# Attention in a hybrid block: where the softmax is scaled, and which side of P V is stationary

## Chip, cores and metric

One core of one Trainium2 chip. The metric is the device time of one execution in microseconds (us), the median of three runs.

## The reference, cut to what matters

The kernel computes one layer of a hybrid encoder block in float32: RMS norm, one input projection, two head groups, output projection, SwiGLU feed-forward. The change touches the first head group alone, a banded softmax attention over 1024 tokens with 8 heads of width 64:

```
q = rms_norm(q, q_g); k = rms_norm(k, k_g)
scores = einsum('bcqhd,bckhd->bchqk', qc, kb) * (Dh ** -0.5)
scores = where(valid, scores + bias, -1e30)
p = softmax(scores, axis=-1)
out = einsum('bchqk,bckhd->bcqhd', p, vb)
```

Each chunk of 64 queries sees its own and the 8 chunks before it. The second head group is a gated delta rule, whose input is ready before attention starts and whose work follows attention.

## The kernel before, in words

The program is one list of instructions for each engine, tied by counting semaphores. TensorE runs the input projection (L336), then attention, then the delta rule (L1737 to L1875), then the output projection (L347) and the feed-forward (L1916, L1941), with no gap planned between them.

**Attention.** Work is cut into NV = 32 units: 4 pairs of heads times 8 query tiles of 128 tokens. The tiles of a pair come in the order TILE_ORDER = (0, 7, 1, 6, 2, 5, 3, 4), so that their numbers of key tiles nt are 1, 5, 2, 5, 3, 5, 4, 5, in all 30 key tiles a pair, or 60 blocks of 128x128 for the two heads (s = 0, 1). For one unit v:

- `att_scores` (TensorE, L1685 to L1696): for each key tile and head one matmul, stationary the query columns of that head (64 partitions), moving 128 key columns. The two heads sit in different halves of the rows.
- L1550 (VectorE): adds the bias, takes the maximum, writes SX. `att_exp` (ScalarE, L821 to L825): exp in place with the row sum. L1564 (VectorE): the reciprocal of the two row sums.
- L732 (GpSimd): multiplies each SX, 128 queries x nt*128 keys, by the reciprocal of its row. It is the only work of GpSimd in this stage.
- `att_turn` (TensorE, L1698 to L1714): one transpose per block, so that keys come to the partitions. It waits for the scaled SX, and for the copies of the unit before (one PSUM region). L1555 (VectorE, head 0) and L1073, L1076 (ScalarE, head 1 and the fifth key tiles) copy the turned blocks to PT, which has two buffers.
- `att_pv` (TensorE, L1716 to L1727): the output comes turned, 64 head columns on the partitions. Stationary is V (128 keys x 64 columns), moving is PT (128 keys x 128 queries); head 0 writes partitions 0 to 63 and head 1 partitions 64 to 127 of the same PSUM columns, alternately.
- L1560 (VectorE): copies the 128x128 result over the queries in PROJ and counts `ao`.

A f32 matmul of this kernel leaves two records, a transpose one. The order on TensorE is written out by hand:

```
for v in range(NV):
    if v + 2 < NV:
        att_scores(pe, v + 2)
    att_turn(pe, v)
    if v >= 1:
        att_pv(pe, v - 1)
att_pv(pe, NV - 1)
```

VectorE takes in its turn v: bias of v, PT copy of v - 2, output copy of v - 3, reciprocal of v. ScalarE takes exp of v, then the PT copies of v - 2. Scores have one PSUM buffer, so `att_scores(v)` waits for the bias of v - 1. `att_pv(v)` waits for the output copy of v - 1. After the last unit TensorE issues the first step of the delta rule (L1737).

Of the kernel before, what the change touches and what calls it, by code (L numbers as in the profile page):

```python
# [15 lines left out]
F32 = mybir.dt.float32  # L16
F32R = mybir.dt.float32r
ACT = mybir.ActivationFunctionType
# [3 lines left out]
P = 128  # L22
# [115 lines left out]
def hymba_block(nc, x, units, gain_mix, gain_q, gain_k, bias_rev, gain_att, conv_w, a_log, dt_bias,  # L138
                gain_dn, gain_ffn, w_gate, w_up, w_down, bias_ext, bias_rows, kept, hidden, down_t, out):
    with ExitStack() as ctx:  # L140
# [3 lines left out]
        def sem(name):  # L144
            return ctx.enter_context(nc.semaphore(name))
# [46 lines left out]

        att_layout = [("pad_att", [P, 5, NHD, P], F32),
                      ("BIAS", [P, 6, KEYS], F32),
                      ("SX", [P, 2 * UNITS, KEYS], F32), ("PT", [P, 2, 2 * KEYS], F32)]
        dn_two = ["NL", "KB", "VBD", "IN", "QD", "KD", "UT", "TT"]
        dn_one = ["KS", "EX", "DD", "BR", "PP", "WT", "VNEW", "OSQ", "ORS", "STATE"]

# [8 lines left out]
            [("S324", [P, 3, 2, 4, HALF], F32R), ("WR", [P, 4, 2, HALF], F32R)],  # L207
            [("pad_s", [P, 2, 2, 4, HALF], F32), ("UVD", [P, 2, 4, HALF], F32)])
        ctx.enter_context(nc.sbuf_tensor("region1", [P, 2 * KT * T], F32))
        _, BIAS, SX, PT = att  # L210
        DG, DB, KS, EX, DD, BR, PP, WT, VNEW, OSQ, ORS, STATE, NL, KB, VBD, IN, QD, KD, UT, TT = dna
        WO = outs[0]
        S324, WR = ffn1
# [137 lines left out]
        def add_rows(dve, t, bank):  # L351
# [3 lines left out]

        J = {n: sem("side_" + n) for n in ("sq", "split", "mm", "free", "rs", "normed", "q_gain", "ones")}

        A = {n: sem("att_" + n) for n in  # L360
             ("gt_turned", "masked", "scores", "biased", "prob", "turned", "pt0", "pt1", "pv", "inv", "scaled", "ao",
              "sq", "sums", "ln", "rs", "mix")}

        G = {n: sem("gate_" + n) for n in ("in", "act", "dve", "cum")}
# [28 lines left out]
            first = 8 * s * P  # L393
            return slice(first, first + unit_of(v)[2] * P)

        PV_COLS = slice(28 * P, 29 * P)

        def main(v):
            return min(unit_of(v)[2], 4)
# [23 lines left out]
        def turned(v, first, n):  # L423
            return PT[:, v % 2, first * P:(first + n) * P]
# [46 lines left out]
        with nc.Block() as block:  # L471
# [205 lines left out]
            def _(pool):  # L677
# [48 lines left out]
                pool.wait_ge(J["normed"], 16 + FREE0)  # L726
                pool.wait_ge(J["free"], Z0 + FREE0)
                dn_pool_first(pool, (None, 0))
                for v in range(NV):
                    pool.wait_ge(A["inv"], v + 1)  # L730
                    for s in range(2):
                        pool.tensor_scalar(sx(v, s), sx(v, s), stat(row_inv, v, s), None, ALU.mult).then_inc(A["scaled"], 1)  # L732
                for m in range(NT):
                    dn_pool(pool, (None, m))
                    if m < NT - 1:
# [251 lines left out]
            def _(act):  # L987
# [75 lines left out]
                        act.activation(proj_banks(at((i, off))), bank_pair(slot_of((i, off)), 4),  # L1063
                                       ACT.Silu).then_inc(banks_free, 1)

                for v in range(NV + 2):
                    if v < NV:
                        for s in range(2):
                            att_exp(act, v, s)
                    if v >= 2:  # L1070
                        w = v - 2
                        att_copy(act, w, 1)
                        act.activation(turned(w, 4, main(w)), ps_cols[:, turned_cols(w, 1)], ACT.Copy).then_inc(A["pt1"], 1)  # L1073
                        if tail(w):
                            att_copy(act, w, 2)
                            act.activation(turned(w, 8, 2), ps_cols[:, 24 * P:26 * P], ACT.Copy).then_inc(A["pt1"], 1)  # L1076
# [369 lines left out]
            def _(dve):  # L1446
# [15 lines left out]
                        norm_lo(dve, "inp", m - 1, (HT[:, 0, :, :], HT[:, 1, :, :]), 0)  # L1462
                dve.wait_ge(small_in, 9 * 16)
                dve.wait_ge(consts, 2)
                dve.tensor_copy(ones_r[:, :], ones[:, :]).then_inc(J["ones"], 1)
                dve.tensor_copy(ones_pair_r[:, :], ones_pair[:, :]).then_inc(J["ones"], 1)

                dve.wait_ge(A["gt_turned"], 1)
                dve.tensor_copy(gates[:, :, :], ps[:, 2, 0:NT * 8].rearrange("p (m c) -> p m c", c=8)).then_inc(G["in"], 1)
# [12 lines left out]
                                         in1=alog_row[:, :].unsqueeze(1).to_broadcast([P, NT, NHD]),  # L1482
                                         op0=ALU.mult, op1=ALU.mult).then_inc(G["dve"], 1)

                dve.tensor_scalar(gq_col[:, :], gq_col[:, :], float(DHA) ** -0.5, None, ALU.mult).then_inc(J["q_gain"], 1)
                dve.wait_ge(J["q_gain"], 1)
                def attention_qk(t, gain):
                    side_split(dve, t, t)
                    side_norm(dve, back(t, 1), back(t, 1), gain[:, 0:1])
# [46 lines left out]
                for v in range(NV + 3):  # L1536
                    if v < NV:
                        pair, qb, nt, kb0 = unit_of(v)
                        two = bias_of(pair)
                        if v % NT == 0:  # L1540
                            dve.wait_ge(bias_in[pair], 16)


                            dve.memset(two[CHUNK:P, :, 0:CHUNK], NEG).then_inc(A["masked"], 1)
                            dve.memset(two[0:CHUNK, :, KEYS - CHUNK:KEYS], NEG).then_inc(A["masked"], 1)
                            dve.wait_ge(A["masked"], 2 * pair + 2)
                        for s in range(2):
                            dve.wait_ge(A["scores"], 2 * v + s + 1)
                            ge(dve, A["turned"], turned_count(v - UNITS + 1, -1) if v >= UNITS else 0)
                            dve.tensor_tensor_reduce(sx(v, s), ps_cols[:, score_cols(v, s)], two[:, s, (BAND - nt) * P:KEYS],  # L1550
                                                     -1.0, 3.0e38, ALU.add, ALU.min, stat(neg_max, v, s)).then_inc(A["biased"], 1)
                    if 2 <= v < NV + 2:
                        w = v - 2
                        att_copy(dve, w, 0)
                        dve.tensor_copy(turned(w, 0, main(w)), ps_cols[:, turned_cols(w, 0)]).then_inc(A["pt0"], 1)  # L1555
                    if v >= 3:
                        w = v - 3
                        pair, qb, nt, kb0 = unit_of(w)
                        dve.wait_ge(A["pv"], w + 1)
                        dve.tensor_copy(PROJ[:, Q0 + pair, qb * P:(qb + 1) * P], ps_cols[:, PV_COLS]).then_inc(A["ao"], 1)  # L1560
                    if v < NV:
                        i = 2 * (v % UNITS)
                        dve.wait_ge(A["prob"], 2 * v + 2)
                        dve.reciprocal(row_inv[:, i:i + 2], row_sum[:, i:i + 2]).then_inc(A["inv"], 1)  # L1564

                dve.wait_ge(A["ao"], NPAIR * NT + AO0)
# [130 lines left out]

            def att_turn(pe, v):  # L1698
                for s in range(2):
                    pe.wait_ge(A["scaled"], 2 * v + s + 1)  # L1700
                    if v >= 1:
                        if s == 0:
                            pe.wait_ge(A["pt0"], v)
                        else:
                            pe.wait_ge(A["pt1"], copied_count(v - 1, 1))
                    for j in range(main(v)):
                        first = turned_cols(v, s).start + j * P
                        mm = pe.transpose(ps_cols[:, first:first + P], sx(v, s)[:, j * P:(j + 1) * P], ident[:, :])  # L1708
                    mm.then_inc(A["turned"], 1)
                if tail(v):  # L1710
                    ge(pe, A["pt1"], copied_count(v, 0))
                    for s in range(2):
                        mm = pe.transpose(ps_cols[:, (24 + s) * P:(25 + s) * P], sx(v, s)[:, 4 * P:5 * P], ident[:, :])
                    mm.then_inc(A["turned"], 1)  # L1714

            def att_pv(pe, v):  # L1716

                pair, qb, nt, kb0 = unit_of(v)
                pe.wait_ge(A["pt0"], v + 1)
                pe.wait_ge(A["pt1"], copied_count(v + 1, 0))  # L1720
                pe.wait_ge(A["ao"], v + AO0)
                for j in range(nt):
                    for s in range(2):
                        first = (kb0 + j) * P + s * DHA
                        mm = pe.matmul(ps_cols[s * DHA:(s + 1) * DHA, PV_COLS], PROJ[:, V0 + pair, first:first + DHA],  # L1725
                                       turned(v, 4 * s + j if j < 4 else 8 + s, 1), start=(j == 0), stop=(j == nt - 1))
                mm.then_inc(A["pv"], 1)  # L1727

            def dn_pe_rows(pe, t):

# [231 lines left out]
            def _(pe):  # L1962
# [19 lines left out]
                    mm = pe.transpose(ps[:, 2, m * 8:(m + 1) * 8], GT[0:8, m * P:(m + 1) * P], ident[0:8, 0:8])  # L1982
                mm.then_inc(A["gt_turned"], 1)
                pe.wait_ge(consts, 2)
                pe.wait_ge(J["ones"], 2)
                with pe.Fori(0, 4) as i:
                    for off in (1, 2):
                        project(pe, (i, off))
# [24 lines left out]
                for v in range(NV):  # L2013
                    if v + 2 < NV:
                        att_scores(pe, v + 2)
                    att_turn(pe, v)
                    if v >= 1:
                        att_pv(pe, v - 1)
                att_pv(pe, NV - 1)

                pe.wait_ge(A["biased"], 2 * NV)
                pe.wait_ge(A["pt0"], NV)
# [106 lines left out]
```

## Time and profile before

| | |
|---|---|
| median of three runs | 1472.6 us (1470.2 to 1473.73) |
| the profiled execution | 1473.59 us, its span 1471.9 us |
| granted TensorE clock, mean | 0.987 |
| attention, first score matmul to first L1737 | 371.78 to 480.46 us |
| TensorE matmul / weight load busy | 1392.5 / 1165.8 us |
| GpSimd busy, of it L732 | 798.1 / 93.8 us |

Instructions are grouped by line, engine, operation and shape. PE is TensorE's matmul, PEld its weight load, which overlaps it. Of a matmul, the tile named first behind the arrow is the moving side and the second the stationary one. Matmuls are pipelined: a record lasts about 0.27 us, while the next one starts much sooner. So the cost of a group of n records is read from the start of one group to the start of the next, or inside a group as (its length less one record's) divided by n - 1.

### The profile page before, as it was taken

How to read it: one execution, taken by the hardware profiler on the slowest of the kernel's cores; microseconds unless marked ns; L12 is line 12 of the kernel's file. 1: busy time of each engine (PE TensorE's matmuls, PEld its weight loads, DVE VectorE, ACT ScalarE, POOL GpSimd, SP SyncE). 2: the span in 40 equal slices, each digit the busy share in tenths (PEclk: the TensorE clock that was granted, in tenths of full speed). 3: DMA queues.
4: the chain of work that ended last, by engine and by line, in shares of the span. 5: the costliest groups of instructions: out<-in, count | busy, mean ns of one | idle time of the engine just before them, and what ended most of it. 6: DMA issues, size and time to landing. Idle time of an engine off the chain costs nothing.

```text
span 1471.9 us, 20648 instructions
## 1 busy us (share of the span) xinstructions
PE 1392.5 (95%) x7678; PEld 1165.8 (79%) x7678; DVE 760.9 (52%) x1142; ACT 588.7 (40%) x956; POOL 798.1 (54%) x582
## 2 busy tenths in 40 slices
PE   5999999999899789999999869999999999999999
PEld 5888888888677578888888657888888888878887
DVE  5222145540566466777535855555555555734652
ACT  5455247720565243243322423333333333444441
POOL 6223332221899535533211858887878877655542
PEclk9999999999999899999999988999999999999999
DMA  5311111110200002002121124444444444787664
GB/s 187 116 43 43 43 43 43 43 52 24 83 2 2 0 1 73 0 0 100 34 110 63 38 77 173 165 165 165 164 165 165 164 157 148 266 306 234 197 192 153
DMA packets 45321, 154.52 MB, mean 105 GB/s; under 512 B 5800, under 2 KB 5808, under 8 KB 38200
## 3 DMA queue, kind: packets, MB, share of 16 engines
q1 hardware_dynamic: 43888, 149.74, 28.9%
q10 hardware_dynamic: 1352, 3.70, 0.7%
q8 instruction: 51, 0.84, 0.2%
q14 instruction: 30, 0.25, 0.1%
HBM read 113.29 MB, written 42.75 MB: 106 GB/s over the span
## 4 chain that ended last, share of the span: by engine, by line
PE 78%; DVE 8%; ACT 5%; issue 3%; POOL 3%; DMA 3%; ACTq 0%; SPq 0%; DVEq 0%; POOLq 0%
PE ps L1916 25%; PE ps L336 20%; PE ps L1941 11%; PE ps L347 5%; PE ps L1825 2%; PE ps L1867 2%; PE ps L1693 2%; PE ps L1725 2%; POOL SX L732 1%; PE ps L1861 1%; DMA RAB<-down_t 1%; PE ps L1708 1%; DVE TT L1285 1%; PE ps L1748 1%; PE ps L1674 1%
## 5 line engine op out<-in xcount | busy, mean ns | idle before, releaser
L336 PE MATMUL ps<-HT,SPLIT 128*128 128x512 f32 (+1 forms) x1488 | 326.0, 379 | 0.3 <-POOL SPLIT L288 0.3
L336 PEld LDWEIGHTS ps<-HT,SPLIT 128*128 128x128 f32 x1488 | 267.9, 190 | 51.0 <-POOL SPLIT L288 0.3
L1941 PE MATMUL ps<-S,HI 128*128 128x512 f32 x616 | 189.8, 389 | 1.9 <-POOL S L783 1.9
L783 POOL TENSOR_TENSOR S<-RAB,S 128x512 fp32r<-128x512 f32 x77 | 108.8, 1418 | 92.8 <-ACT S L970 92.5
L286 POOL CAST SPLIT<-RAW 128x1024 fp32r<-128x1024 f32 x31 | 32.8, 1057 | 231.0 <-PE ps L336 125.9
L1941 PEld LDWEIGHTS ps<-S,HI 128*128 128x128 f32 x616 | 115.5, 188 | 26.4 <-issue 2.3
L1916 PE MATMUL ps<-HI,WR 128*128 128x512 f32 x360 | 117.8, 397 | 7.7 <-ACT UV L935 4.2
L1916 PE MATMUL ps<-S,WR 128*128 128x512 f32 x516 | 120.8, 390 | 2.0 <-DVE S L1348 1.6
L1941 PE MATMUL ps<-S,LO 128*128 128x512 f32 x308 | 119.8, 389 | 0.0
L1916 PEld LDWEIGHTS ps<-S,WR 128*128 128x128 f32 x516 | 96.7, 188 | 22.8 <-issue 2.0
L1421 DVE TENSOR_TENSOR LO<-RAB,HI 128x512 fp32r<-128x512 f32 x77 | 65.2, 857 | 94.2 <-ACT HI L967 94.2
L1916 PE MATMUL ps<-HI,WX 128*128 128x512 f32 x344 | 113.1, 390 | 0.1
L732 POOL TENSOR_SCALAR SX<-SX,row_inv 128x640 f32<-128x640 f32 (+4 forms) x64 | 93.8, 1484 | 8.1 <-DVE row_inv L1564 7.9
L634 POOL TENSOR_TENSOR WR<-RAWG,WR 128x512 fp32r<-128x512 f32 x44 | 61.9, 1417 | 57.4 <-ACT WR L925 57.4
L967 ACT ACTIVATE HI<-RAB 128x512 fp32r<-128x512 f32 x77 | 48.8, 633 | 108.5 <-PE ps L1941 63.1
L1916 PEld LDWEIGHTS ps<-HI,WR 128*128 128x128 f32 x360 | 69.1, 192 | 23.7 <-issue 7.8
L1916 PE MATMUL ps<-S,WX 128*128 128x512 f32 x276 | 69.0, 401 | 13.0 <-ACT UV L940 12.0
L634 POOL TENSOR_TENSOR WX<-RAWU,WX 128x512 fp32r<-128x512 f32 x33 | 44.7, 1366 | 60.3 <-ACT WX L925 60.3
L634 POOL TENSOR_TENSOR WR<-RAWU,WR 128x512 fp32r<-128x512 f32 x44 | 64.1, 1468 | 24.4 <-ACT WR L925 24.4
L288 POOL TENSOR_TENSOR SPLIT<-RAW,SPLIT 128x1024 fp32r<-128x1024 f32 x31 | 75.2, 2425 | 2.5
L1916 PEld LDWEIGHTS ps<-HI,WX 128*128 128x128 f32 x344 | 64.8, 189 | 14.1 <-issue 0.5
L1916 PEld LDWEIGHTS ps<-S,WX 128*128 128x128 f32 x276 | 53.2, 194 | 25.4 <-issue 13.5
(269 smaller groups left out, 2829.4 us busy)
## 6 DMA issues: line engine op xcount, KB each, us to landing
hidden<-HB SPq DMA_DIRECT2D x11, 1792.0 KB, 6.6
RAB<-hidden SPq DMA_DIRECT2D x77, 256.0 KB, 3.1
RAW<-units SPq DMA_DIRECT2D x37, 512.0 KB, 3.6
RAWG<-w_gate SPq DMA_DIRECT2D x11, 1024.0 KB, 10.8
RAWU<-w_up SPq DMA_DIRECT2D x11, 1024.0 KB, 4.9
RAWD<-w_down SPq DMA_DIRECT2D x11, 1024.0 KB, 8.8
down_t<-RAWD SPq DMA_DIRECT2D x11, 1024.0 KB, 3.8
RAB<-down_t SPq DMA_DIRECT2D x44, 256.0 KB, 3.8
```

Of the source, the lines that this page charges most:

```text
L286: pool.tensor_copy(dst[:, 0, :], RAW[:, slot, :]).then_inc(hi_done, 1)
L288: pool.tensor_tensor(dst[:, 1, :], RAW[:, slot, :], dst[:, 0, :].bitcast(F32), ALU.subtract).then_inc(split_done, 1)
L336: mm = pe.matmul(ps[:, bank + a // HALF, a % HALF:a % HALF + width], w, right[other][:, k, a:a + width], start=(k == 0 and part == 0 and o ...
L347: mm = pe.matmul(ps[:, bank + dh, :], left(part), unit[:, other, dh * HALF:(dh + 1) * HALF], start=(first and part == 0 and other == 0), s ...
L634: pool.tensor_tensor(weights(n)[:, 1, :], raw_block(u, RAW_AT[i]), weights(n)[:, 0, :].bitcast(F32), ALU.subtract).then_inc(F["lo"], 1)
L732: pool.tensor_scalar(sx(v, s), sx(v, s), stat(row_inv, v, s), None, ALU.mult).then_inc(A["scaled"], 1)
L783: pool.tensor_tensor(down_b(q, 1), RAB[:, q % RAWS, 1, :], down_b(q, 0).bitcast(F32), ALU.subtract).then_inc(R["b_lo"], 1)
L967: act.activation(down_a(q, 0), RAB[:, q % RAWS, 0, :], ACT.Copy).then_inc(R["hi"], 1)
L1421: dve.tensor_tensor(down_a(q, 1), RAB[:, q % RAWS, 0, :], down_a(q, 0).bitcast(F32), ALU.subtract).then_inc(R["a_lo"], 1)
L1693: mm = pe.matmul(ps_cols[:, first:first + P], PROJ[rows, Q0 + pair, qb * P:(qb + 1) * P], PROJ[rows, K0 + pair, (kb0 + j) * P:(kb0 + j + 1 ...
L1916: mm = pe.matmul(ps[:, bank, :], weights(n)[:, part, k * P:(k + 1) * P], left_block(i, other, k), start=(i in (1, 5, 6, 7) and k == 0 and ...
L1941: mm = pe.matmul(ps[:, bank + t, :], down_a(q, part)[:, t * P:(t + 1) * P], down_b(q, other), start=(p == 0 and i in (1, 6, 5, 7) and part ...
```

## The change

GpSimd's L732 is gone. TensorE turns the unscaled exponentials. P V is one group for each head: stationary is now PT (128 keys x 128 queries), moving is V (128 keys x 64 columns), so queries come out on the partitions and the row factor can be applied when VectorE evicts the result to a new tile PVS (two buffers). A new transpose `att_back` turns PVS, and ScalarE copies it to PROJ and counts `ao`. Three semaphores of the set-up are merged into one. The core of the diff:

```diff
-                for v in range(NV):
-                    pool.wait_ge(A["inv"], v + 1)
-                    for s in range(2):
-                        pool.tensor_scalar(sx(v, s), sx(v, s), stat(row_inv, v, s), None, ALU.mult).then_inc(A["scaled"], 1)
...
-                for v in range(NV + 2):
+                for v in range(NV + 4):
+                    if v >= 4:
+                        w = v - 4
+                        pair, qb, nt, kb0 = unit_of(w)
+                        act.wait_ge(A["back"], w + 1)
+                        act.activation(PROJ[:, Q0 + pair, qb * P:(qb + 1) * P], ps_cols[:, BACK_COLS], ACT.Copy).then_inc(A["ao"], 1)
...
                         dve.wait_ge(A["pv"], w + 1)
-                        dve.tensor_copy(PROJ[:, Q0 + pair, qb * P:(qb + 1) * P], ps_cols[:, PV_COLS]).then_inc(A["ao"], 1)
+                        dve.wait_ge(A["inv"], w + 1)
+                        ge(dve, A["back"], w - 1)
+                        i = 2 * (w % UNITS)
+                        dve.tensor_tensor(PVS[:, w % 2, :, :], ps_cols[:, PV_COLS].rearrange("p (s c) -> p s c", c=DHA),
+                                          row_inv[:, i:i + 2].unsqueeze(2).to_broadcast([P, 2, DHA]), ALU.mult
+                                          ).then_inc(A["pvs"], 1)
...
                 for s in range(2):
-                    pe.wait_ge(A["scaled"], 2 * v + s + 1)
+                    pe.wait_ge(A["prob"], 2 * v + s + 1)
...
-                for j in range(nt):
-                    for s in range(2):
-                        first = (kb0 + j) * P + s * DHA
-                        mm = pe.matmul(ps_cols[s * DHA:(s + 1) * DHA, PV_COLS], PROJ[:, V0 + pair, first:first + DHA],
-                                       turned(v, 4 * s + j if j < 4 else 8 + s, 1), start=(j == 0), stop=(j == nt - 1))
+                for s in range(2):
+                    first = PV_COLS.start + s * DHA
+                    for j in range(nt):
+                        keys = (kb0 + j) * P + s * DHA
+                        mm = pe.matmul(ps_cols[:, first:first + DHA], turned(v, 4 * s + j if j < 4 else 8 + s, 1),
+                                       PROJ[:, V0 + pair, keys:keys + DHA], start=(j == 0), stop=(j == nt - 1))
                 mm.then_inc(A["pv"], 1)
+
+            def att_back(pe, v):
+
+                pe.wait_ge(A["pvs"], v + 1)
+                pe.transpose(ps_cols[:, BACK_COLS], PVS[:, v % 2, :, :].rearrange("p s c -> p (s c)"), ident[:, :]
+                             ).then_inc(A["back"], 1)
...
                     if v + 2 < NV:
                         att_scores(pe, v + 2)
+                    if v >= 2:
+                        att_back(pe, v - 2)
                     att_turn(pe, v)
                     if v >= 1:
                         att_pv(pe, v - 1)
+                att_back(pe, NV - 2)
                 att_pv(pe, NV - 1)
+                att_back(pe, NV - 1)
```

BACK_COLS are 128 columns of the PSUM bank that also holds PV_COLS.

## Rows read from the trace of the kernel before

**Rows 1.** Stage table, 406 to 432 us, inside attention: busy time of each engine, granted clock.

```profile
core 0: us, PE busy (x) PEld busy (x) DVE busy (x) ACT busy (x) POOL busy (x), PEclk, DMA share, GB/s
...
406.00:432.00 26.00, 25.49 (x311) 20.64 (x308) 17.43 (x59) 16.02 (x44) 24.08 (x17) 1.00 0.01 3
```

**Rows 2.** The page's costliest groups: busy, mean ns of one, idle before.

```profile
L732 POOL TENSOR_SCALAR SX<-SX,row_inv 128x640 f32<-128x640 f32 (+4 forms) x64 | 93.8, 1484 | 8.1 <-DVE row_inv L1564 7.9
```

**Rows 3.** Who waited for whom, 372 to 482 us: total, times, longest.

```profile
PEld ps L1708 <- POOL SX L732: 6.5, 17, 1.4
...
PE ps L1708 <- ACT PT L1076: 1.4, 4, 0.4
PE ps L1708 <- POOL SX L732: 1.2, 1, 1.2
```

**Rows 4.** Start and end of attention, in order of time: start, length, group.

```profile
371.78 0.49 PE L1693 MATMUL ps<-PROJ 64*128 64x128 f32 x4 [1.49 <-ACT PROJ L1063]
...
479.22 1.31 PE L1725 MATMUL ps<-PT,PROJ 128*64 128x128 f32 x20 [0.48 <-DVE PROJ L1560]
...
480.46 0.73 PE L1737 MATMUL ps<-DG,ones_r 128*128 128x512 f32 x2
```

**Rows 5.** TensorE in order of time inside one pair.

```profile
414.50 1.16 PE L1693 MATMUL ps<-PROJ 64*128 64x128 f32 x16
415.60 0.88 PE L1708 MATMUL ps<-ident,SX 128*128 128x128 f32 x6
416.40 1.31 PE L1725 MATMUL ps<-PT,PROJ 128*64 128x128 f32 x20
417.64 1.39 PE L1693 MATMUL ps<-PROJ 64*128 64x128 f32 x20
418.96 1.09 PE L1708 MATMUL ps<-ident,SX 128*128 128x128 f32 x8
419.89 0.38 PE L1713 MATMUL ps<-ident,SX 128*128 128x128 f32 x2
420.20 0.88 PE L1725 MATMUL ps<-PT,PROJ 128*64 128x128 f32 x12
421.01 0.49 PE L1693 MATMUL ps<-PROJ 64*128 64x128 f32 x4
```

**Rows 6.** The chain that ended last: the same group one pair apart.

```profile
410.06 1.24 PE ps L1725 x20
...
435.40 1.24 PE ps L1725 x20
```

**Rows 7.** Groups by line and shape: busy, mean ns of one; L1809 lies in the delta rule.

```profile
L1725 PEld LDWEIGHTS ps<-PT,PROJ 128*64 128x64 f32 x480 | 25.6, 136 | 5.8 <-issue 5.4
...
L1748 PEld LDWEIGHTS ps<-PROJ,KS 128*128 128x128 f32 x128 | 14.9, 192 | 4.1 <-issue 4.1
...
L1809 PE MATMUL ps<-PROJ,ones_r 128*128 128x512 f32 x16 | 7.5, 593 | 0.0
...
L824 ACT ACTIVATE SX<-SX,neg_max 128x640 f32<-128x640 f32 x32 | 26.3, 821 | 33.4 <-DVE neg_max L1550 33.4
...
L1560 DVE COPY PROJ<-ps 128x128 f32<-128x128 f32 x32 | 9.2, 287 | 15.5 <-PE ps L1725 15.5
...
L1073 ACT ACTIVATE PT<-ps 128x128 f32<-128x128 f32 x4 | 1.0, 253 | 0.0
```

**Rows 8.** TensorE in order of time in the delta rule, f32, full array.

```profile
483.33 2.02 PE L1748 MATMUL ps<-PROJ,KS 128*128 128x128 f32 x16 [1.67 <-DVE DD L1209]
...
504.10 1.06 PE L1861 MATMUL ps<-PP,UT 128*128 128x128 f32 x8
...
506.61 1.88 PE L1809 MATMUL ps<-PROJ,ones_r 128*128 128x512 f32 x4
```

**Rows 9.** Weight loads from the f32 matmul L1992 on, which has 32 moving columns.

```profile
146.54 0.42 PEld L1992 LDWEIGHTS ps<-gstep,tri 128*128 128x128 f32 x2
146.88 0.76 PEld L336 LDWEIGHTS ps<-HT,SPLIT 128*128 128x128 f32 x4
```

**Rows 10.** Weight loads of transposes with 8 moving columns.

```profile
50.82 0.57 PEld L1982 LDWEIGHTS ps<-ident,PROJ 8*128 8x128 f32 x8
```

More of the change, by code:

```diff
@@ L194, in hymba_block @@
                       ("BIAS", [P, 6, KEYS], F32),
-                      ("SX", [P, 2 * UNITS, KEYS], F32), ("PT", [P, 2, 2 * KEYS], F32)]
+                      ("SX", [P, 2 * UNITS, KEYS], F32), ("PT", [P, 2, 2 * KEYS], F32), ("PVS", [P, 2, 2, DHA], F32)]
         dn_two = ["NL", "KB", "VBD", "IN", "QD", "KD", "UT", "TT"]
@@ L209, in hymba_block @@
         ctx.enter_context(nc.sbuf_tensor("region1", [P, 2 * KT * T], F32))
-        _, BIAS, SX, PT = att
+        _, BIAS, SX, PT, PVS = att
         DG, DB, KS, EX, DD, BR, PP, WT, VNEW, OSQ, ORS, STATE, NL, KB, VBD, IN, QD, KD, UT, TT = dna
@@ L354, in add_rows @@
             dve.tensor_tensor(row, ps[:, bank:bank + 2, :], row, ALU.add).then_inc(rows_added, 1)
-        J = {n: sem("side_" + n) for n in ("sq", "split", "mm", "free", "rs", "normed", "q_gain", "ones")}
+        J = {n: sem("side_" + n) for n in ("sq", "split", "mm", "free", "rs", "normed", "consts")}
         A = {n: sem("att_" + n) for n in
-             ("gt_turned", "masked", "scores", "biased", "prob", "turned", "pt0", "pt1", "pv", "inv", "scaled", "ao",
+             ("gt_turned", "masked", "scores", "biased", "prob", "turned", "pt0", "pt1", "pv", "inv", "pvs", "back", "ao",
               "sq", "sums", "ln", "rs", "mix")}
@@ L394, in score_cols @@
             return slice(first, first + unit_of(v)[2] * P)
-        PV_COLS = slice(28 * P, 29 * P)
+        PV_COLS, BACK_COLS = slice(28 * P, 29 * P), slice(29 * P, 30 * P)
         def main(v):
@@ L1069, in _ @@
                             att_exp(act, v, s)
-                    if v >= 2:
+                    if 2 <= v < NV + 2:
                         w = v - 2
@@ L1464, in _ @@
                 dve.wait_ge(consts, 2)
-                dve.tensor_copy(ones_r[:, :], ones[:, :]).then_inc(J["ones"], 1)
-                dve.tensor_copy(ones_pair_r[:, :], ones_pair[:, :]).then_inc(J["ones"], 1)
+                dve.tensor_copy(ones_r[:, :], ones[:, :]).then_inc(J["consts"], 1)
+                dve.tensor_copy(ones_pair_r[:, :], ones_pair[:, :]).then_inc(J["consts"], 1)
                 dve.wait_ge(A["gt_turned"], 1)
@@ L1483, in _ @@
                                          op0=ALU.mult, op1=ALU.mult).then_inc(G["dve"], 1)
-                dve.tensor_scalar(gq_col[:, :], gq_col[:, :], float(DHA) ** -0.5, None, ALU.mult).then_inc(J["q_gain"], 1)
-                dve.wait_ge(J["q_gain"], 1)
+                dve.tensor_scalar(gq_col[:, :], gq_col[:, :], float(DHA) ** -0.5, None, ALU.mult).then_inc(J["consts"], 1)
+                dve.wait_ge(J["consts"], 3)
                 def attention_qk(t, gain):
@@ L1563, in _ @@
                         dve.wait_ge(A["prob"], 2 * v + 2)
+                        ge(dve, A["pvs"], v - UNITS + 1)
                         dve.reciprocal(row_inv[:, i:i + 2], row_sum[:, i:i + 2]).then_inc(A["inv"], 1)
@@ L1984, in _ @@
                 pe.wait_ge(consts, 2)
-                pe.wait_ge(J["ones"], 2)
+                pe.wait_ge(J["consts"], 2)
                 with pe.Fori(0, 4) as i:
```

## The prediction, made before the change was run

> **What bounds the kernel now.** I read the stage table first. In attention GpSimd is busy for 24.08 of 26 us and TensorE shows 25.49 of 26 [rows 1]. GpSimd's time there is L732, 93.8 us in 64 instructions, the one kind that the change takes away [rows 2]. The list of waits says how much the rest waits for that engine: TensorE's transposes waited 6.5 + 1.2 us for SX from GpSimd, 18 times [rows 3]. The stage lasts from 371.78 to 480.46, 108.7 us [rows 4]. That is the most its removal alone can give back, and only if nothing is late behind it.
>
> Busy time of a pipelined engine says little, so I priced TensorE from starts in the timeline [rows 5]:
>
> - P V: 20 records from 416.40 to 417.64 are 1.24 us, 12 records from 420.20 to 421.01 are 0.81 us: 0.054 us a record and 0.16 us a group.
> - Scores: 20 records from 417.64 to 418.96 are 1.32 us, 16 from 414.50 to 415.60 are 1.10 us: 0.056 us a record and 0.20 us a group.
> - Transposes: 10 from 418.96 to 420.20 are 1.24 us, 6 from 415.60 to 416.40 are 0.80 us: 0.11 us each and 0.14 us a group.
>
> A pair of heads has 8 groups of each kind, 120 records of P V, 120 of scores and 60 transposes. That is 7.8 + 8.3 + 7.7 = 23.8 us. The same group comes again one pair later after 435.40 - 410.06 = 25.3 us [rows 6]. So TensorE's own work is 94% of the period. It is the bound already, with GpSimd (93.8 us in the stage, 23.5 us a pair) just beneath it; only 1.5 us a pair are waits. For four pairs the work is 95.2 us, and 13.5 us of the 108.7 are waits, those at the start and the end among them.
>
> **P V, the term that decides.** The count of matmuls stays at 240, or 480 records. What changes is the shape. Before, two facts make a record cheap. It loads only 64 columns: its load lasts 136 ns against 192 ns for 128 columns [rows 7]. And the two heads use different halves of the columns, so they run side by side: a record with 128 moving columns on the full array takes (2.02 - 0.28)/15 = 0.116 us at L1748 and (1.06 - 0.28)/7 = 0.111 us at L1861 [rows 8], twice the 0.054 us of here.
>
> After, the stream of a record is short: at L1809, 512 columns take (1.88 - 0.59)/3 = 0.43 us a record [rows 8], with 0.59 us as the mean of one [rows 7], so 64 columns take 0.054 us. But each record needs a fresh load of 128x128. No row shows 64 moving columns behind a full load. The nearest is L1992 with 32: its two loads start at 146.54 and, the second, 0.42 us less one load of 0.19 us later, at 146.77, and the next load, of another line, follows at 146.88 [rows 9]. So a full f32 load keeps the next one off for 0.11 us even when almost nothing streams. That agrees with the length of loads: 64 columns more cost 56 ns, so 128 columns cost 112 ns. The bounds from both sides:
>
> - 0.054 us a record, if the load hides altogether (the stream alone) or runs as fast as those of transposes: eight loads at L1982 take (0.57 - 0.14)/7 = 0.061 us each [rows 10].
> - 0.165 us, if load and stream do not overlap: 0.111 + 0.054.
>
> I take 0.111 us, by L1992, the row it is nearest to; L1861, where both sides need some 0.11 us and still one record takes 0.111, says that they do overlap. The term is 480 x (0.111 - 0.054) = +27.4 us.
>
> The Trainium skill says in TensorE: Matmul & The Clock Gate, section "Part 3: Packing small matmuls", that a weight load overlaps matmuls in flight only when their row groups differ. By that rule the sum would take the upper bound, as all P V loads use all rows. L1748 and L1861 use all rows too and cost 0.116 and 0.111 us, not 0.22, so the trace speaks against it.
>
> **The other parts.**
>
> - `att_back` adds 32 transposes, 32 x 0.11 = +3.5 us on TensorE.
> - Groups. The 0.14 to 0.20 us a group come where the shape of the array in use changes, three times a unit (half rows, full, half columns). After, back, turn and P V are all full, so two changes are left: 32 x -0.16 = -5.1 us. The bounds are 0 and -5.1; the gaps seen in the delta rule between full groups that need not wait are no wider than one record, so I take -5.1.
> - TensorE's work therefore grows from 95.2 to 95.2 + 27.4 + 3.5 - 5.1 = 121.0 us, or 30.3 us a pair, above the whole period of now (25.3 us).
> - GpSimd's 93.8 us go. Since TensorE is now the bound by far, this frees only the 7.7 us of waits at most. Part of them is not won: behind the same transposes stand the PT copies of ScalarE, which already end some waits (L1076, 1.4 us in 4 times [rows 3]). They come after the bias and the two exps of the unit ahead, of which an exp is 0.82 us [rows 7] and the bias about as long, so some 3.5 us behind its scores with the copies themselves. With P V longer, TensorE has about 3 to 4 us of its own to do in that time, so some of these waits remain: I count 5.5 of the 7.7 us as won. Bounds: 1.5 and 7.7.
> - The eviction on VectorE: a multiply of 128x128 in place of a copy of 0.287 us [rows 7], both from PSUM: nothing. VectorE has 8 us of 26 free [rows 1].
> - ScalarE takes 32 copies of 128x128 at 0.253 us [rows 7], +8.1 us on an engine with 10 of 26 us free: hidden under TensorE. But they stand ahead of the exps of unit v + 2 in its queue and wait for `back` of v - 2. The transposes of `back` come right behind the scores of v + 2 on TensorE, and those exps need the bias of these scores first, 0.8 us, so the copy fits in that time: nothing. If that cover fails, it is 0.3 us a unit.
> - `att_pv(v)` now waits for a longer chain: output of v - 1 evicted by VectorE, turned, copied by ScalarE (one PSUM bank serves both). Scores cover the first part and the transposes of the unit the second. At the units with one or two key tiles these are short (0.3 to 0.5 us against some 0.65 us of chain): +0.5 us a pair, +2.0 us. Bounds 0 and 32 x 0.5 = 16 us.
> - At the end nothing covers this chain. Before, P V of the last unit waits 0.48 us for a copy [rows 4]; now for eviction, transpose and copy, about 0.3 + 0.3 + 0.25 + 0.3 of hand-overs = 1.15 us. And `att_back` of the last unit stands ahead of L1737: eviction 0.3 us, hand-over and transpose 0.4 us. In all +1.4 us.
> - GpSimd's queue is empty of this loop, but what follows there needs L1737's result, so nothing starts earlier. The DMAs and the merged set-up semaphores are not on the path: nothing.
>
> **Sum.** +27.4 + 3.5 - 5.1 - 5.5 + 2.0 + 1.4 = +23.7 us. All stages behind attention follow on the same TensorE queue, so the end moves by as much: the profiled execution's 1473.6 us become 1497.3. The median shown is 1 us lower than that execution, so I predict 1496.3 us, call it 1496.
>
> **The rivals.**
>
> 1. The load is hidden or short. Then P V costs 0.055 to 0.061 us a record, TensorE's work is 95.2 + 0.5 (or + 3.4) + 3.5 - 5.1 = 94 to 97 us, and the end of GpSimd's scaling decides: -7.7 at best, +3.4 for chain and end. That gives 1472.6 - 5.5 = 1467 to 1472 us, say 1469. For it: loads of transposes show that 128 f32 columns can enter in 0.061 us. Against it: every load of a matmul with 128 columns lasts about 190 ns, not 140, and L1992. It decides if a P V record costs less than 0.063 us. Chance 0.10, of it 0.06 faster by over 0.2% and 0.04 within.
> 2. Load and stream do not overlap when the stream is short. 0.165 us a record adds 480 x 0.054 = 26 us, less some 3 us of waits that it covers: 1519 us. Against it, L1861. This is also the time that the row-group rule would give. Chance 0.05.
> 3. The hand-over through one PSUM bank and three engines is late at every unit, not only at short ones: 14 us more than counted, 1510 us. For it: VectorE and ScalarE work in strict order and the chain has four hand-overs. Against it: both are well behind TensorE's 30 us a pair in work. Chance 0.06.
>
> The Trainium skill's TensorEngine Tiling, section "Performance Considerations", advises for 64 moving columns to swap the sides and use two column tiles; the kernel before is that form, and the change leaves it. By the rule P V should double, to about the price I took; the 0.054 us against 0.111 us of a full record agree.
>
> **How the numbers follow.** My forecast has chance 0.79. Its own bounds: a record at 0.107 or 0.116 us is -2 or +2.4 us; groups up to +5; waits won 1.5 or 7.7, +4 or -2: 1489 to 1506. The range for 8 in 10 takes in part of rival 3 and of a record priced between the bounds: 1483 to 1511. A measurement of this kernel tells about 0.2% (3 us) from no change; that limit gives 0.06 faster, 0.04 same, 0.90 slower.
>
> **What would show it.** In the changed kernel's timeline a P V group of 20 records should start 2.2 us ahead of what follows it, with loads of 128x128 at 190 ns; the period of a pair should be near 31 us, the stage near 132 us; GpSimd should be idle and the waits of the transposes for it gone. Records of P V at 0.055 to 0.06 us, or a wait of L1725 for ScalarE's copy in most units, would prove me wrong.

## The result, and the profile after

| | before | changed |
|---|---|---|
| median, first comparison | 1472.3 us | 1502.2 us |
| ratio | | 1.0198 (1.0185 to 1.0211) |
| median, second comparison | 1474.4 us | 1502.4 us |
| ratio | | 1.0188 (1.0166 to 1.0210) |
| span of the profiled execution | 1471.9 us | 1500.9 us |
| attention, first score matmul to first delta rule matmul | 371.78 to 480.46, 108.7 us | 370.42 to 504.15, 133.7 us |

The change makes the kernel slower by 28 to 30 us. The forecast was 1496 us, +23.7.

The stage table of the changed kernel, 20 us inside attention, in the columns of [rows 1]:

```profile
432.00:452.00 20.00, 19.57 (x199) 18.01 (x199) 10.61 (x35) 10.12 (x31) 0.00 (x0) 1.00 0.01 1
```

GpSimd is idle, VectorE and ScalarE are each idle for about half of the time, and weight loads (the second number) cover 90% of the time; they were 79% in [rows 1]. TensorE in order of time, the counterpart of [rows 5]; P V is now L1733, scores L1700, transposes L1715 and L1720, the turning back L1740:

```profile
446.06 0.41 PE L1715 MATMUL ps<-ident,SX 128*128 128x128 f32 x2 [0.17 <-ACT PT L1074]
446.50 2.42 PE L1733 MATMUL ps<-PROJ,PT 128*128 128x64 f32 x20
448.84 1.39 PE L1700 MATMUL ps<-PROJ 64*128 64x128 f32 x20
450.16 0.33 PE L1740 MATMUL ps<-ident,PVS 128*128 128x128 f32 x1
450.33 1.04 PE L1715 MATMUL ps<-ident,SX 128*128 128x128 f32 x8
451.20 0.38 PE L1720 MATMUL ps<-ident,SX 128*128 128x128 f32 x2
451.42 1.00 PE L1733 MATMUL ps<-PROJ,PT 128*128 128x64 f32 x8
452.35 1.16 PE L1700 MATMUL ps<-PROJ 64*128 64x128 f32 x16
...
459.15 1.45 PE L1733 MATMUL ps<-PROJ,PT 128*128 128x64 f32 x12
460.53 0.49 PE L1700 MATMUL ps<-PROJ 64*128 64x128 f32 x4
```

P V of 20 records takes 448.84 - 446.50 = 2.34 us, where it took 1.24. Eight records take 0.93 and twelve 1.38 us, so a record costs (1.38 - 0.93)/4 = 0.112 us; by the twenty and the eight it is 0.117. Scores are as before (1.32 us). Ten transposes take 1.09 us instead of 1.24: no change of shape stands ahead of them now (in e4 below they follow the scores again, and ten take 1.15 us). Added up from start to start over the pair, P V takes 13.9 us where it took 7.8, the turning back 1.3, the scores 8.3 as before, and the transposes with their waits 7.5 where they took 9.3. The loads of P V by line and shape, against 136 ns in [rows 7]:

```profile
L1733 PEld LDWEIGHTS ps<-PROJ,PT 128*128 128x128 f32 x480 | 57.0, 194 | 2.9 <-issue 2.9
```

The period of a pair, from the chain that ended last, as in [rows 6]:

```profile
415.45 2.42 PE ps L1733 x20
...
446.50 2.42 PE ps L1733 x20
```

It is 31.05 us, against 25.34. The end of attention, from the last P V but one on, against [rows 4]:

```profile
497.05 1.90 PE L1733 MATMUL ps<-PROJ,PT 128*128 128x64 f32 x16
...
500.12 3.43 PE L1733 MATMUL ps<-PROJ,PT 128*128 128x64 f32 x20 [0.46 <-ACT PROJ L1067]
503.94 0.48 PE L1740 MATMUL ps<-ident,PVS 128*128 128x128 f32 x1 [0.38 <-DVE PVS L1564]
504.15 1.19 PE L1751 MATMUL ps<-DG,ones_r 128*128 128x512 f32 x2
505.14 1.05 PE L1751 MATMUL ps<-DB,ones_r 128*128 128x512 f32 x2
507.86 3.75 PE L1762 MATMUL ps<-PROJ,KS 128*128 128x128 f32 x16 [1.67 <-DVE DD L1210]
```

In the kernel before, the last P V but one starts here, so that 480.46 - 477.64 = 2.8 us were left of the stage from there; now it is 504.15 - 497.05 = 7.1 us:

```profile
477.64 1.09 PE L1725 MATMUL ps<-PT,PROJ 128*64 128x128 f32 x16
```

Here is something that the forecast did not hold: the last P V group takes 3.43 us, not 2.4, and the first grams of the delta rule (L1762) 3.75 us, where the same line took 2.02 in [rows 8]. The stage tables of a second profile of the changed kernel and of the kernel before, same columns, show why:

```profile
498.00:502.00 4.00, 3.16 (x24) 2.86 (x23) 0.29 (x1) 0.33 (x2) 0.00 (x0) 0.90 0.01 2
502.00:506.00 4.00, 3.62 (x14) 3.03 (x13) 0.78 (x2) 0.28 (x1) 0.00 (x0) 0.50 0.00 0
506.00:510.00 4.00, 2.33 (x10) 1.84 (x9) 0.69 (x1) 1.71 (x4) 1.27 (x1) 0.50 0.01 4
```

```profile
480.00:484.00 4.00, 2.33 (x20) 1.66 (x17) 1.47 (x3) 1.08 (x2) 0.77 (x1) 1.00 0.00 0
484.00:488.00 4.00, 2.01 (x17) 1.58 (x15) 1.38 (x2) 2.62 (x4) 3.19 (x4) 1.00 0.00 0
```

The granted clock is at 0.50, the 1.2 GHz level, during the last P V and the first delta rule steps. In the kernel before the same steps ran at 2.4 GHz; there the clock falls as well, but only after the grams (0.50 from 490 to 494 us).

### The profile page after: what moved, and what is told of

It reads as the page before. It is cut to its first block, busy times and chain, and to the rows that moved or that the text cites. A ratio compares the mean times of both kernels' runs of the same rounds, so it can differ in the third digit from the quotient of the medians.

```text
span 1500.9 us, 20741 instructions
## 1 busy us (share of the span) xinstructions
PE 1420.1 (95%) x7710; PEld 1203.4 (80%) x7710; DVE 765.7 (51%) x1142; ACT 596.4 (40%) x988; POOL 704.5 (47%) x518
## 4 chain that ended last, share of the span: by engine, by line
PE 80%; DVE 8%; ACT 4%; issue 3%; DMA 3%; POOL 1%; SPq 0%; ACTq 0%; DVEq 0%; POOLq 0%
PE ps L1930 24%; PE ps L336 19%; PE ps L1955 11%; PE ps L347 5%; PE ps L1733 4%; PE ps L1839 2%; PE ps L1700 2%; PE ps L1881 2%; PE ps L1715 1%; PE ps L1875 1%; PE ps L1762 1%; DMA RAB<-down_t 1%; DVE TT L1286 1%; PE ps L1681 1%; PE ps L323 1%
## 5 line engine op out<-in xcount | busy, mean ns | idle before, releaser
L608 POOL TENSOR_TENSOR DD<-DD,causal 128x512 f32<-128x512 f32 x8 | 10.1, 1265 | 195.8 <-DVE DD L1210 195.8
L1930 PE MATMUL ps<-S,WX 128*128 128x512 f32 x276 | 68.8, 401 | 12.3 <-ACT UV L936 11.9
L634 POOL TENSOR_TENSOR WR<-RAWU,WR 128x512 fp32r<-128x512 f32 x44 | 64.1, 1467 | 24.2 <-ACT WR L921 24.2
L1930 PEld LDWEIGHTS ps<-S,WX 128*128 128x128 f32 x276 | 53.3, 194 | 24.2 <-issue 12.3
```

The lines of the kernel that those rows point to most:

```text
L634: pool.tensor_tensor(weights(n)[:, 1, :], raw_block(u, RAW_AT[i]), weights(n)[:, 0, :].bitcast(F32), ALU.subtract).then_inc(F["lo"], 1)
L1930: mm = pe.matmul(ps[:, bank, :], weights(n)[:, part, k * P:(k + 1) * P], left_block(i, other, k), start=(i in (1, 5, 6, 7) and k == 0 and ...
```

## The experiments

Nine more kernels were run, and both kernels of the comparison once more. Differences are to the kernel before in the same comparison (median 1473.9 for e1 to e4, 1473.8 for e5 to e8, 1473.6 for e9, 1474.4 for the last two); the changed kernel stands at +28.0 to +29.9.

| run | median us | ratio to before (95%) | attention us |
|---|---|---|---|
| e1_no_scale | 1471.1 | 0.9982 (0.9969 to 0.9996) | 106.2 |
| e2_swap_only | 1489.2 | 1.0114 (1.0092 to 1.0136) | 126.0 |
| e3_after_old_pv | 1477.9 | 1.0030 (1.0018 to 1.0042) | 111.1 |
| e4_no_back | 1489.7 | 1.0115 (1.0096 to 1.0135) | 124.4 |
| e5_moving_128 | 1499.8 | 1.0175 (1.0158 to 1.0192) | 134.4 |
| e6_moving_32 | 1507.8 | 1.0227 (1.0210 to 1.0244) | 141.7 |
| e7_turn_twice | 1491.9 | 1.0115 (1.0094 to 1.0135) | 125.4 |
| e8_fill_end | 1498.8 | 1.0170 (1.0153 to 1.0187) | 132.8 |
| e9_copy_earlier | 1475.6 | 1.0013 (0.9999 to 1.0026) | 111.1 |
| after_again | 1502.4 | 1.0188 (1.0166 to 1.0210) | 133.7 |
| before_again | 1475.2 | 1.0003 (0.9988 to 1.0018) | 109.6 |

**e1_no_scale: what GpSimd's work was worth.** On the kernel before:

```diff
-                for v in range(NV):
-                    pool.wait_ge(A["inv"], v + 1)
-                    for s in range(2):
-                        pool.tensor_scalar(sx(v, s), sx(v, s), stat(row_inv, v, s), None, ALU.mult).then_inc(A["scaled"], 1)
...
-                    pe.wait_ge(A["scaled"], 2 * v + s + 1)
+                    pe.wait_ge(A["prob"], 2 * v + s + 1)
```

> The kernel before with GpSimd's multiply left out (the softmax is not divided by its row sum). Theory: TensorE's own work was 95 of 108.7 us of the stage, so only the waits for the scaled SX can go, 5.5 us (1.5 to 7.7): 1467 us. Rival (GpSimd set the pace of the stage): the period of a pair falls clearly under TensorE's counted 23.8 us, or the gain is over 8 us: below 1464 us. Rival (another wait takes its place at once): within 1 us of 1472.

It gave 2.8 us, at the low end of the theory's 1.5 to 7.7. The period of a pair only falls from 25.34 to 426.33 - 401.22 = 25.11 us, and no transpose waits for GpSimd any more:

```profile
401.22 1.24 PE ps L1721 x20
...
426.33 1.24 PE ps L1721 x20
```

So taking 93.8 us of work from an engine that was busy for 93% of the stage was worth 0.2% of the kernel. The forecast read 7.7 us of waits for it out of [rows 3], but attention became only 2.5 us shorter. A part of the difference is the reading: the 1.2 us on the matmuls are one wait that the loads count too. The first line lists it on PE, the second on PEld:

```profile
476.84 0.66 PE L1708 MATMUL ps<-ident,SX 128*128 128x128 f32 x4 [1.20 <-POOL SX L732]
...
476.83 0.42 PEld L1708 LDWEIGHTS ps<-ident,SX 128*128 128x128 f32 x4 [1.44 <-POOL SX L732]
```

So it was 6.5 us at most. For the rest, other waits stood close behind, which are named in part only. ScalarE's PT copies end 7 waits of the transposes, 1.7 us, and the time without a named releaser ahead of their loads is 4.3 us, where it was 1.7.

**e2_swap_only and e3_after_old_pv: P V alone, from both sides.** The first makes only the swap of P V in the kernel before, the second undoes only it in the changed kernel:

```diff
-                for j in range(nt):
-                    for s in range(2):
-                        first = (kb0 + j) * P + s * DHA
-                        mm = pe.matmul(ps_cols[s * DHA:(s + 1) * DHA, PV_COLS], PROJ[:, V0 + pair, first:first + DHA],
-                                       turned(v, 4 * s + j if j < 4 else 8 + s, 1), start=(j == 0), stop=(j == nt - 1))
+                for s in range(2):
+                    first = PV_COLS.start + s * DHA
+                    for j in range(nt):
+                        keys = (kb0 + j) * P + s * DHA
+                        mm = pe.matmul(ps_cols[:, first:first + DHA], turned(v, 4 * s + j if j < 4 else 8 + s, 1),
+                                       PROJ[:, V0 + pair, keys:keys + DHA], start=(j == 0), stop=(j == nt - 1))
```

> The kernel before with P V alone turned round (stationary PT, moving V); GpSimd still scales, VectorE copies the result as before, so it stays unturned in PROJ. Theory (each full f32 load costs 0.11 us): P V 480 x 0.057 = +27.4, groups -4.6, GpSimd's waits hidden -6: about +17 us, 1489 us, period of a pair 29.5 us. Rival (the hand-over through three engines, and not P V, is what costs): within 4 us of before.

> The changed kernel with P V alone put back to stationary V on two column halves; eviction with the factor, transpose and copy stay (so the factor meets the wrong side and the output is left turned). Theory: -27.4 + 5.1 and some 4 us of waits that come back, 1502 - 18 = about 1484 us or less (1478 to 1486). Rival (the chain of eviction, transpose and copy costs most of it): above 1492 us.

The swap alone costs 15.4 us (by the ratio 16.8), with GpSimd still scaling, and the period of a pair is 29.64 us. TensorE's longer work covers GpSimd's: the transposes with their waits take 7.5 us a pair here too, where they took 9.3. Undoing the swap wins 24 us, to 1.0030 of the kernel before, the lower edge of what was expected. P V in order of time in e3:

```profile
411.15 1.31 PE L1732 MATMUL ps<-PT,PROJ 128*64 128x128 f32 x20
412.39 1.39 PE L1700 MATMUL ps<-PROJ 64*128 64x128 f32 x20
```

It is 1.24 us again. The rest of the change (no scaling on GpSimd, chain through eviction, transpose and copy) together costs only some 4 us without the swap. This carries the main point: the shape of P V makes up the larger part of the loss. The two costs, 15.4 and 4.1 us, do not add up to the 28 to 30 of the whole change. In a pair they are 4.30 us (e2) and 25.63 - 25.34 = 0.29 us (e3) of 5.71. Turning back costs 1.3 us a pair in e3 as well, but there the transposes and their waits fell from 9.3 to 8.2 us, which paid for most of it; in the changed kernel the longer P V has taken up that slack already.

**e4_no_back: what the turning back costs.** VectorE writes `PROJ[:, Q0 + pair, ...]` in place of PVS and counts `ao`; `att_back` and ScalarE's copy are left out:

```diff
-                        dve.tensor_tensor(PVS[:, w % 2, :, :], ps_cols[:, PV_COLS].rearrange("p (s c) -> p s c", c=DHA),
+                        dve.tensor_tensor(PROJ[:, Q0 + pair, qb * P:(qb + 1) * P].rearrange("p (s c) -> p s c", c=DHA), ps_cols[:, PV_COLS].rearrange("p (s c) -> p s c", c=DHA),
...
-                    if v >= 2:
-                        att_back(pe, v - 2)
...
-                att_back(pe, NV - 2)
...
-                att_back(pe, NV - 1)
```

> The changed kernel without the turning back: VectorE writes the scaled result straight to PROJ and counts ao (the output is left unturned). Theory: 32 transposes at 0.11 = -3.5, waits for the chain -2 to -4, the end -2 to -4 with its half clock: -8 to -11 us, 1491 to 1494 us. Rival (chain late at every unit): -15 us or more. If the 4.0 us lost in the down projection hang on the time at which it starts, they may go or stay here.

It is 12.7 us faster than the changed kernel by the medians and 10.8 to 12.3 by the ratios, at or above the upper edge of the 8 to 11 expected. Its attention stage is 133.7 - 124.4 = 9.3 us shorter. The period is 29.64 us, so 4 x 1.41 = 5.6 us are the 32 transposes with their share of waits. From the last P V but one to the delta rule it takes 4.6 us in place of 7.1, so 2.5 us lie at the end. Some 1.0 us lies before the first P V and is not the edit's: from 370 to 384 us the granted clock is 0.76 here and 0.63 in the changed kernel's profile, and the two profiles of the kernel before show the same two values (0.76 with attention at 108.7 us, 0.63 at 109.6). At the end its last P V group takes 2.42 us, not 3.43, and L1756, the line of the grams, 2.02 us:

```profile
492.62 2.42 PE L1727 MATMUL ps<-PROJ,PT 128*128 128x64 f32 x20 [0.48 <-DVE PROJ L1558]
...
497.71 2.02 PE L1756 MATMUL ps<-PROJ,KS 128*128 128x128 f32 x16 [1.67 <-DVE DD L1205]
```

**e5_moving_128 and e6_moving_32: is a P V record paced by its load?** Only the number of moving columns in the changed kernel differs. The edit of e6 is shown; e5 moves `keys:keys + P` from the pair's first column on, into 128 output columns for each head:

```diff
-                        mm = pe.matmul(ps_cols[:, first:first + DHA], turned(v, 4 * s + j if j < 4 else 8 + s, 1),
-                                       PROJ[:, V0 + pair, keys:keys + DHA], start=(j == 0), stop=(j == nt - 1))
+                        mm = pe.matmul(ps_cols[:, first:first + 32], turned(v, 4 * s + j if j < 4 else 8 + s, 1),
+                                       PROJ[:, V0 + pair, keys:keys + 32], start=(j == 0), stop=(j == nt - 1))
```

> The changed kernel with both heads' V (128 columns) moving in each P V matmul instead of one head's 64; VectorE reads the first half only (the output is one head's V for both). Theory (P V is paced by its load of 128x128, 0.11 us, and a stream of 128 f32 columns also takes 0.107 to 0.11): within 3 us of the changed kernel, about 1503 us, 20 records still 2.3 us. Rival (paced by the stream, 0.054 us for 64 columns, plus a fixed cost of each record): +480 x 0.05 = +25 us, 1527 us.

> The changed kernel with 32 moving columns in each P V matmul (half of the output columns are left out). Theory (load-paced): no change, within 3 us of the changed kernel, 20 records still 2.3 us. Rival (the stream adds to the load, at least in part): 480 x 0.027 = -13 us, 1489 us.

TensorE in order of time, first e5, then e6:

```profile
421.91 1.06 PE L1733 MATMUL ps<-PROJ,PT 128*128 128x128 f32 x8
422.89 1.16 PE L1700 MATMUL ps<-PROJ 64*128 64x128 f32 x16
...
424.81 2.44 PE L1733 MATMUL ps<-PROJ,PT 128*128 128x128 f32 x20
427.17 1.39 PE L1700 MATMUL ps<-PROJ 64*128 64x128 f32 x20
```

```profile
389.79 0.98 PE L1733 MATMUL ps<-PROJ,PT 128*128 128x32 f32 x8
390.70 1.16 PE L1700 MATMUL ps<-PROJ 64*128 64x128 f32 x16
...
392.61 2.36 PE L1733 MATMUL ps<-PROJ,PT 128*128 128x32 f32 x20
394.90 1.27 PE L1700 MATMUL ps<-PROJ 64*128 64x128 f32 x18
```

With 128 moving columns 20 records take 2.36 us and 8 take 0.98; with 32 they take 2.29 and 0.91. Both give (20 less 8 records) 1.38/12 = 0.115 us a record, and 64 columns gave 0.117 by the same difference. Four times the stream changes the cost of a record by nothing that can be seen and that of a group by 0.07 us. So the stream does not set the pace. That the load of 128 columns does is what is left by the forecast's reading of [rows 9]; no run changed the load of a full-array record alone, so a fixed cost of 0.11 us for each such record is not ruled out. In time e5 is the same as the changed kernel within its uncertainty. e6 was expected to be the same too, and is 4 to 6 us slower; that is taken up below.

**e7_turn_twice: was TensorE really the bound before?** In `att_turn` of the kernel before:

```diff
-                    for j in range(main(v)):
+                    for j in [*range(main(v)), *range(main(v))]:
```

> The kernel before with the 208 transposes of L1708 issued twice, the same blocks to the same place. It adds 208 x 0.11 = 22.9 us of work to TensorE and nothing to the others. Theory (TensorE is the bound at 95% of the period, some 6 us of waits for GpSimd go under the new work): +15 to +21 us, 1488 to 1495 us. Rival (GpSimd sets the pace and TensorE's time is cover): well under +10 us.

22.9 us of added work lengthen attention by 125.4 - 108.7 = 16.7 us (15.8 against the second profile of the kernel before) and the kernel by 17 to 18. So 6 to 7 us of it went under waits, as the theory had it, and the rest shows in full.

**e8_fill_end: the clock at the end.** Changed kernel, with the same two lines ahead of each of `att_back(NV - 2)`, `att_pv(NV - 1)` and `att_back(NV - 1)`; ahead of the first stands a wait for the last bias:

```diff
+                for j in range(4):
+                    pe.transpose(ps_cols[:, j * P:(j + 1) * P], ident[:, :], ident[:, :])
```

> The changed kernel with three times four transposes of the identity into free score banks, ahead of the last two turn-backs and of the last P V, where TensorE waits. Theory (those waits let the granted clock fall to 0.5 before the last P V group, which took 3.43 in place of 2.3 us, and again under the first delta rule steps): the clock stays at 1.0 through the last P V, and 2 to 4 us come back: 1498 to 1500 us. Rival (the clock falls all the same, because of what follows): within 1 us of the changed kernel, or slower by up to 1.3 us, the price of the fill.

It is 3.5 us faster than the changed kernel by the medians, 2.5 by the spans (1498.3 against 1500.7 and 1500.9). The intervals of the ratios just touch, so the size is rough; what happened shows in the rows. Its clock and its matmuls there:

```profile
502.00:506.00 4.00, 2.79 (x19) 2.04 (x17) 1.26 (x3) 1.36 (x3) 0.00 (x0) 1.00 0.00 0
506.00:510.00 4.00, 2.02 (x16) 1.86 (x16) 1.17 (x3) 2.34 (x3) 2.84 (x3) 1.00 0.00 0
```

```profile
500.60 2.42 PE L1733 MATMUL ps<-PROJ,PT 128*128 128x64 f32 x20
...
506.46 2.02 PE L1762 MATMUL ps<-PROJ,KS 128*128 128x128 f32 x16 [1.67 <-DVE DD L1210]
```

The twelve useless transposes cost less than they bring: they fill the waits for the chain, and the clock stays at 1.00 through the last P V and the grams. It is 0.78 from 510 to 514 us, so it falls after them, as in the kernel before.

**e9_copy_earlier: the waits that are left in the kernel before.** ScalarE's copy of head 1 moves between the two exps:

```diff
                     if v < NV:
-                        for s in range(2):
-                            att_exp(act, v, s)
+                        att_exp(act, v, 0)
                     if v >= 2:
                         w = v - 2
                         att_copy(act, w, 1)
...
+                    if v < NV:
+                        att_exp(act, v, 1)
```

> The kernel before with one thing moved: ScalarE copies head 1 of the turned blocks of unit v - 2 between the two exps of unit v, not behind both. Theory (TensorE's remaining waits, 1.5 us a pair, are for those copies at the units with one or two key tiles as much as for GpSimd): the period of a pair falls from 25.3 to 24.5 us or so, -1 to -4 us. Rival (GpSimd, 23.5 us a pair, gets its second exp later and now ends the waits): no change or +1 to +3 us.

No gain: the ratio is 1.0013 (0.9999 to 1.0026), and attention is 2.4 us longer. The rival holds; the transposes now wait more for GpSimd than in [rows 3] (the two lines count the same waits in part, as in e1):

```profile
PEld ps L1710 <- POOL SX L732: 9.9, 17, 1.4
...
PE ps L1710 <- POOL SX L732: 5.7, 12, 1.2
```

No version beat the kernel before but e1, which leaves out the division.

**after_again and before_again: how steady the parts are.**

> The changed kernel once more, for a second profile. Theory (the 4.0 us more in the down projection are the luck of one execution's DMA): the wait of its matmuls for the DMA of down_t is again between 2.3 and 4.7 us and need not be the larger one; the difference to the kernel before is 27 to 30 us. Rival (the change lengthens that wait by way of its later start): 4.5 us or more again, and the difference is 29 to 31 us.

> The kernel before once more, for a second profile: the down projection's wait for its DMA varies from one execution to the other by 1 us or more (theory), or is again 2.3 us (rival: fixed by the kernel). The attention stage is again 108.7 us within 0.5.

The changed kernel's attention repeats at 133.7 us, and the difference of the medians is 28.0 us. The kernel before has 109.6 us where 108.7 within 0.5 was expected; the 0.9 us more lie at the start, where the clock differs (see e4). The down projection does not repeat as well. Its matmuls wait once for a DMA of down_t; the wait in the four profiles, first the kernel before (twice), then the changed one (twice), as total, times and longest:

```profile
PE ps L1941 <- POOL S L783: 1.9, 1, 1.9
```

```profile
PE ps L1941 <- POOL S L783: 2.9, 1, 2.9
```

```profile
PE ps L1955 <- POOL S L779: 4.3, 1, 4.3
```

```profile
PE ps L1955 <- POOL S L779: 4.1, 1, 4.1
```

GpSimd is named because it has the last step behind that DMA. In e3, whose attention ends only 2 us later than before, the wait is 3.7 us; in e2, which is shifted by 16 us, it is 2.1 us, no longer than in the two profiles of before. So the time at which the down projection starts does not explain it. What does stays open. A part of the difference is not the wait but what comes behind it. Stage tables just behind the wait, of the kernel before (twice) and of the changed one:

```profile
1304.00:1308.00 4.00, 4.00 (x19) 3.32 (x18) 2.08 (x3) 3.69 (x8) 3.01 (x4) 1.00 0.80 260
```

```profile
1303.00:1307.00 4.00, 4.00 (x12) 3.12 (x12) 2.06 (x2) 4.00 (x9) 2.96 (x3) 0.57 0.84 231
```

```profile
1330.00:1334.00 4.00, 4.00 (x11) 3.13 (x12) 2.17 (x3) 4.00 (x9) 3.14 (x2) 0.59 0.74 213
```

Behind the wait of 1.9 us the granted clock stays at 1.00; behind those of 2.9 and 4.3 us it is at 0.57 and 0.59, and in the second profile of the changed kernel (4.1 us) at 0.58.

## Why the prediction held, and where it missed

- **The bound.** TensorE's own work set the pace before (23.8 of 25.3 us a pair): e7 shows it, as e1 does from the other side.
- **P V.** The term was 480 x 0.057 = +27.4 us, from a record at 0.111 us by L1992. It measured 0.112 to 0.117, and e5 and e6 show that the stream does not set it. Rival 1 (hidden load, 1469 us) and rival 2 (load and stream one behind the other) both fall. On the second, the rule of the Trainium skill (TensorE: Matmul & The Clock Gate, "Part 3: Packing small matmuls") that a load overlaps matmuls in flight only with other row groups does not hold here: in e5 a load of 0.11 us and a stream of 128 f32 columns (0.107 us, a quarter of the 0.43 us that 512 columns take at L1809) share all rows and still make 0.115 us a record, not 0.22.
- **Turning back and groups.** 0.11 us for each turn-back and -0.16 for each group: the turn-back measures 0.165 from its start to the next group, in which one change of shape is held, and ten transposes fell from 1.24 to 1.09 us. Work and waits were forecast at 30.8 us a pair (30.3 + 0.5) with "near 31" as the sign to look for; 31.05 was measured.
- **Waits for GpSimd.** The term "I count 5.5 of the 7.7 us as won" starts from a sum that counts one wait twice; it was 6.5 us at most. In the kernel before, e1 measures 2.8 us for taking GpSimd's work away. Other waits took the place of the rest; the copies behind the exps, which the forecast named, are one part of them. In the changed kernel the term has another source than the one given: in e2, where GpSimd still scales, the transposes take the same 7.5 us a pair and their loads wait for it 0.6 us in all, so it is the longer P V that covers these waits. That a pair came out near the forecast is in part luck: the waits go, but not for the reason given.
- **The end of attention.** This is the step that failed most: "In all +1.4 us". Its hand-overs were counted, but not that behind them the granted clock falls, during the last P V group, and stays at 0.50 through the grams. From the last P V but one to the delta rule the stage takes 7.1 us, not 2.8. Of these 4.3 us the two longer P V groups (0.8 and 1.1 us at full clock) stand in the P V term; 2.4 are left, of which 1.0 is the clock's (3.43 us in place of 2.42). So the hand-overs alone came to the 1.4 us forecast, and the clock was missing. e8 brings back 2.5 to 3.5 us in all by filling the waits.
- **"All stages behind attention follow, so the end moves by as much."** Attention grew by 25.0 us in the first pair of profiles and by 24.2 in the second, the forecast being 23.7; some 0.9 us of the first is the clock at the start of the stage, which differs between the two profiles of the kernel before as well. But from the first delta rule matmul to the first down projection the changed kernel takes 777.8 and 777.5 us, against 776.4 and 775.6, most of which e8 (775.9) gives back; and the down projection, from the start of its first matmul to that of its last, takes 215.4 and 215.2 us against 211.4 and 214.0. These two come to 5.4 and 3.1 us and make up most of what the forecast lacked: the spans grew by 29.0 and 27.4 us (in the first pair attention also starts 1.4 us earlier). The first is the clock, as far as e8 shows it. Of the second, 2.4 and 1.2 us are the longer wait for the DMA; in the first pair the rest goes with the clock behind it. Why the wait is longer is not explained, and e3, without the swap, has it too (3.7 us), so it may be no effect of P V.
- **Rival 3** (a late hand-over at every unit) did not come. P V waits for ScalarE's copy in 4 of 32 units (total, times and longest, from the list of waits of the changed kernel):

```profile
PE ps L1733 <- ACT PROJ L1067: 1.2, 4, 0.5
```

## What to carry to other kernels

Price a matmul by both of its sides: with full f32 loads a record here costs 0.11 us whether 32 or 128 columns stream, while two records with 64 stationary columns each, on different column halves, share that time. Which of the two, the shorter load or the other column half, makes the latter cheap was not separated. The Trainium skill gives the same advice for 64 moving columns (TensorEngine Tiling, "Performance Considerations": swap the sides and use two column tiles), and undoing it cost 15 us of 1474. An engine that is 93% busy need not be the bound; work out the other engines' own time from start to start before taking its load away for a price.

## What the runs showed of the hardware that was not expected

e6 streams less than the changed kernel at the same pace of records, and is slower. Its granted clock falls in the middle of attention, first between 404 and 412 us (0.89), although TensorE's records leave no more of a gap there than in the changed kernel (7.76 of 8 us in both, and the changed kernel is at 1.00). Stage tables of e6 and of the changed kernel over the same stretch:

```profile
412.00:432.00 20.00, 19.98 (x190) 18.86 (x187) 11.41 (x33) 11.02 (x30) 0.00 (x0) 0.87 0.01 1
```

```profile
412.00:432.00 20.00, 19.81 (x200) 18.41 (x198) 13.08 (x42) 13.35 (x39) 0.00 (x0) 1.00 0.01 2
```

Matmul records fill 19.98 and 19.81 of the 20 us, at 0.87 and at 1.00 of the clock. Over the whole of attention e6 takes 141.7 us, 8.0 more than the changed kernel. Beside the number of moving columns the two programs are the same. What the clock answers to was not tried further.
